# Gated mixer of a two-block transformer: gate rows spread by one product a head, squares added on GpSimd, roots of three heads a block later

## The chip, the cores and the metric

The kernel runs on one core of one Trainium2 chip. Five engines work beside each other, each in the order of its own queue, and are tied together by semaphores: TensorE (PE in the profile; its weight loads are PEld) multiplies matrices into eight PSUM banks, VectorE (DVE) and ScalarE (ACT) do the elementwise work, GpSimd (POOL) does a few elementwise products and sums in SBUF, and SyncE (SP) issues the loads of the weights. The metric is the device time of one execution in microseconds; lower is better.

## The reference, cut to what matters

The program computes two transformer blocks of two layers each, all in float32, for 256 tokens of width 1024. The change lies in one sublayer of it, the gated mixer (mLSTM) that begins the second block. Its reference, cut:

```python
def mlstm_mixer(h, w_in, b_gate, head_gain, w_out):     # 4 heads, key width 128, value width 256
    q, k, v, o, gates = jnp.split(h @ w_in, [...], axis=-1)
    gates = 15 * jnp.tanh((gates + b_gate) / 15)
    ig, lf = gates[..., :4], jax.nn.log_sigmoid(gates[..., 4:])
    def step(carry, inp):                                # over chunks of the tokens
        b = jnp.cumsum(lfb, axis=-1)
        log_d = jnp.where(causal, b[..., :, None] - b[..., None, :] + igb[..., None, :], -jnp.inf)
        m_t = jnp.maximum(jnp.max(log_d, axis=-1), b + m[..., None])
        s = jnp.einsum('bhtd,bhsd->bhts', qb, kb) * jnp.exp(log_d - m_t[..., None])
        ...
        h_out = num / jnp.maximum(jnp.abs(den), jnp.exp(-m_t))[..., None]
    hs = rms_norm_2(hs, head_gain)                       # over the 256 values of a head
    return (hs * jax.nn.sigmoid(o)).reshape(B, S, 1024) @ w_out
```

## The kernel before

Activations stand with features on the partitions and the 256 tokens along the free axis. Every dense product is made of blocks in one long list (PLAN): a block has 128 output features and eight chunks of 128 input features, and each chunk takes three one-pass products (fp32r), because float32 operands are split into a high part rounded to fp32r and the low rest: high by high, low by high, high by low. So a block is 24 products of 128x256. The weights of a block come by DMA into RAW; ACT copies them to WH (`act_split`, three blocks ahead), DVE subtracts to get WL (`dve_split`, two blocks ahead), and PE waits for WL of a block before it begins it (`pe_block`).

The mixer (`pe_mlstm`, `act_mlstm`, `dve_mlstm`, `pool_mlstm`) runs one gate block and then 24 blocks n = 0 to 23, six a head: j = n mod 6 is 0 for keys, 1 for queries, 2 and 3 for values, 4 and 5 for the output gate o. Six more blocks (m = 0 to 5, keys of the next sublayer) and then the output projection mlo follow. Between the blocks each engine does small steps of a head's core: `ml_cores(n)` lists the pairs (head h, step k) with k = n - 6h - 6, so the core of head h begins when block 6(h+1) is done, while the blocks of the next head run. All four engines go through the same list, and the order of the code is the order of each queue:

- Gate steps (`*_gate_core`, n = 0 to 4): the gates of the four heads stand as four rows; DVE and ACT make of them gt[0:4, 4, :] (the running maximum) and gt[0:4, 5, :] (with the cumulated forget gate added).
- k = 0: PE spreads the two rows of head h over all 128 partitions of bank 3 with two float32 products against a column of the identity, and multiplies keys by queries into bank 4. DVE makes the log of the decay (two instructions), ACT takes exp, POOL masks, DVE multiplies by the scores: this last one is signalled as `dm[h]`.
- k = 2: PE waits for `dm[h]` and makes numerator (bank 5) and denominator (bank 6). ACT takes |den| and the squares of the numerator's two halves; DVE takes the maximum with the floor and its scaled square (`dsq`).
- k = 3: PE adds the two squares and the floor's square over the partitions with three float32 products against ones into bank 7 (`SUMS`); ACT (`act_table`) makes the rough root with Ln and Exp, for which the table LOGS is loaded.
- k = 4: DVE refines the root (`dve_newton`, three instructions) and scales the numerator (two instructions, `hg`); POOL multiplies by the output gate (`hgo`).
- k = 5: ACT and DVE split the result into ASH and ASL (`act_part`, `dve_part`), the input of mlo.

Around these, for j = 4 and 5, DVE evicts the block's o into TMP, ACT takes tanh of it (table EXPS, loaded if another is in), and DVE, which waits for this tanh in its queue, makes the gate SO. From n = 10 to 17 DVE also scales a part of another sublayer's memory tokens (`dve_mem_root`), and from n = 12 to 19 ACT and DVE split one (`act_mem`, behind the cores of the same n, and `dve_mem`).

The helpers at L133 to L191 (matmul L142, activation L151, table load L158, tensor_tensor L161, scalar_tensor_tensor L173) record every instruction, so the rows name the helper's line; the tile names tell the steps apart. gt, E3, KQ, SO and HH are parts of SCR.

Of the kernel before, what the change touches and what calls it, by code (L numbers as in the profile page):

```python
# [201 lines left out]
def build_program(nc, cpack, xin, memin, W, out):  # L202
    with ExitStack() as ctx:
# [1838 lines left out]

        at[0] = base
        gt = carve(6, T2)
        KQ = carve(2, 2, T2)
        vtk2 = carve(2, 2, 256)
        RT = carve(2)
# [3 lines left out]
        SO = carve(2, 2, T2)  # L2051
        HH = carve(2, 2, T2)
        ga, gd, gp = sig("gate_act"), sig("gate_dve"), sig("gate_pe")
        gzero = sig("gate_rows_cleared")
        mtanh, so = sig("o_tanh"), sig("o_gate")
        rtp, rtc = sig("ml_root_turned"), sig("ml_root_on_rows")
        bb_, scr, num, den = sig("b_ps"), sig("ml_scores"), sig("num_ps"), sig("den_ps")
# [2 lines left out]

        def ml_cores(n):

            return [(h, n - 6 * h - 6) for h in range(4) if n - 6 * h - 6 in (0, 2, 3, 4, 5)]


        def pe_gate_core(q, k):
# [10 lines left out]
        def pe_ml_core(q, h, k):  # L2077
            s = h % 2
            E = E3[:, s, :]
            if k == 0:  # L2080
                sel = cc("ident", h, 1).broadcast_to([128, 128])
                q.wait_ge(*gd["bm"])
                if h:
                    q.wait_ge(*eb[h - 1])
                    q.wait_ge(*dm[h - 1])
                else:
                    q.wait_ge(*gd["wk"])
                q.matmul(banks[3][:, 0:256], sel, gt[:, 4, :], True, True)
                q.matmul(banks[3][:, 256:512], sel, gt[:, 5, :], True, True).then_inc(*bb_(h))
                key, qry = KQ[:, s, 0, :], KQ[:, s, 1, :]  # L2090
                q.wait_ge(*evd[AT["mlin", 0, 6 * h + 1]])
                if not h:
                    q.wait_ge(*rtc["ml"])
                q.matmul(banks[4][:, 0:256], key[:, 0:128], qry, True, True)
                q.matmul(banks[4][:, 256:384], key[:, 128:256], qry[:, 128:256], True, True).then_inc(*scr(h))
            elif k == 2:
                bn, bd = banks[5], banks[6]
                q.wait_ge(*dm[h])
                q.wait_ge(*eva[AT["mlin", 0, 6 * h + 3]])
                if h:  # L2100
                    q.wait_ge(*hg[h - 1])
                for c in range(2):
                    q.matmul(bn[:, 256 * c:256 * c + 256], vtk2[:, s, 0, 128 * c:128 * c + 128], E[:, 0:256], True,
                             False, True)
                    t = q.matmul(bn[:, 256 * c + 128:256 * c + 256], vtk2[:, s, 1, 128 * c:128 * c + 128], E[:, 256:384],
                                 False, True, True)
                t.then_inc(*num(h))
                if h:
                    q.wait_ge(*ab[h - 1])
                q.matmul(bd[:, 0:256], cc("ones"), E[:, 0:256], True, False, True)  # L2110
                q.matmul(bd[:, 128:256], cc("ones"), E[:, 256:384], False, True, True).then_inc(*den(h))
            elif k == 3:
                key = "ml", h
                q.wait_ge(*(rms["ml", h - 1] if h else rms["mem"]))
                for c in range(2):
                    q.wait_ge(*square[key, c])
                    q.matmul(SUMS[:, 0:T2], cc("ones"), SQ[:, 2 * s + c, 0:T2], c == 0, False)
                q.wait_ge(*dsq[h])
                q.matmul(SUMS[:, 0:T2], cc("ones"), SQ[:, 4 + s, 0:T2], False, True).then_inc(*summed(key))

        def pe_mlstm(q):
            xs = hn_chunks("ml")
# [24 lines left out]
        def act_gate_core(q, k):  # L2147
            if k == 0:
                q.table(EXPS)
                q.wait_ge(*gd["biased"])  # L2150
                q.activation(gt[0:64, 0, :], gt[0:64, 0, :], ACT.Tanh, 1.0 / 15).then_inc(*ga("tanh"))
            elif k == 1:
                q.wait_ge(*gd["f"])
                q.activation(gt[0:4, 2, :], gt[0:4, 1, :], ACT.Abs).then_inc(*ga("abs"))
                q.wait_ge(*ga["abs"])
                q.activation(gt[0:4, 2, :], gt[0:4, 2, :], ACT.Exp, -1.0).then_inc(*ga("exp"))
                q.wait_ge(*ga["exp"])
                q.activation(gt[0:4, 2, :], gt[0:4, 2, :], ACT.Ln, 1.0, cc("one", 0, 1, 0, 4)).then_inc(*ga("ln"))

        def act_ml_core(q, h, k):  # L2160
            s = h % 2
            E = E3[:, s, :]
            if k == 0:
                q.wait_ge(*de[h, 1])
                q.activation(E, E, ACT.Exp, -1.0).then_inc(*ee(h))
                if h > 1:
                    q.wait_ge(*mxn[h - 2])
                q.activation(EBm[:, s, :], banks[3][:, 256:512], ACT.Exp, -1.0).then_inc(*eb(h))
            elif k == 2:
                q.wait_ge(*den[h])  # L2170
                if h:
                    q.wait_ge(*dsq[h - 1])
                q.activation(TMP[:, 4, 0:T2], banks[6][:, 0:256], ACT.Abs).then_inc(*ab(h))
                q.wait_ge(*num[h])
                for c in range(2):
                    q.activation(SQ[:, 2 * s + c, 0:T2], banks[5][:, 256 * c:256 * c + 256],
                                 ACT.Square).then_inc(*square(("ml", h), c))
            elif k == 3:
                act_table(q, ("ml", h), row(RG0 + s, T2), T2, 256, hg[h - 2] if h > 1 else None, 0.0)
            elif k == 5:  # L2180
                act_part(q, "ml", h, ASH[:, 2 * h:2 * h + 2, 0:T2], HH[:, s], use[AT["down1", 2, 7]], hgo[h])

        def act_mlstm(q):
# [38 lines left out]
        def dve_gate_core(q, k):  # L2222
            g = [gt[0:4, i, :] for i in range(6)]
            one = cc("onerow", 0, 256, 0, 4)
            if k == 0:
                q.wait_ge(*evd[AT["gate", 0, 0]])
                q.ts(gt[0:64, 0, :], gt[0:64, 0, :], cc("gatb", 0, 1, 0, 64), ALU.add).then_inc(*gd("biased"))
            elif k == 1:
                q.wait_ge(*rtp["ml"])
                q.copy(RT[:, :], banks[4][:, 0:256].rearrange("p (t c) -> p t c", t=2)[:, :, 0]).then_inc(*rtc("ml"))  # L2230
                q.wait_ge(*ga["tanh"])
                q.ts(gt[0:64, 0, :], gt[0:64, 0, :], 15.0, ALU.mult).then_inc(*gd("capped"))
                q.wait_ge(*gd["capped"])
                q.copy(g[1], gt[32:36, 0, :]).then_inc(*gd("f"))
            elif k == 2:
                q.wait_ge(*ga["ln"])
                q.stt(g[1], g[1], 0.0, g[2], ALU.min, ALU.subtract).then_inc(*gd("log_f"))
                q.wait_ge(*gd["log_f"])
                q.scan(g[3], one, g[1], 0.0, ALU.mult, ALU.add).then_inc(*gd("b"))
                q.wait_ge(*gd["b"])  # L2240
                q.tt(g[2], g[0], g[3], ALU.subtract).then_inc(*gd("w"))
                q.wait_ge(*gd["w"])
                q.wait_ge(*gzero[0])
                q.scan(g[4], one, g[2], 0.0, ALU.mult, ALU.max).then_inc(*gd("m"))
                q.wait_ge(*gd["m"])
                q.tt(g[5], g[3], g[4], ALU.add).then_inc(*gd("bm"))
            elif k == 4:
                q.wait_ge(*gp["w"])
                q.copy(wkt[:, :, :], banks[3][:, 0:8].rearrange("p (i h) -> p i h", i=2)).then_inc(*gd("wk"))

        def dve_ml_core(q, h, k):
# [15 lines left out]
            elif k == 2:  # L2267
                q.wait_ge(*ab[h])
                q.wait_ge(*eb[h])
                q.tt(dn, dn, EBm[:, s, :], ALU.max).then_inc(*mxn(h))  # L2270
                q.wait_ge(*mxn[h])
                q.stt(SQ[:, 4 + s, 0:T2], dn, 2e-6, dn, ALU.mult, ALU.mult).then_inc(*dsq(h))
            elif k == 4:
                r = row(RG0 + s, T2)
                dve_newton(q, ("ml", h), r, SUMS[:, 0:T2], 256, rough["ml", h], 0.0)
                q.wait_ge(*rms["ml", h])
                if h > 1:
                    q.wait_ge(*al["ml", h - 2])
                for c in range(2):
                    t = q.stt(H[:, c, :], banks[5][:, 256 * c:256 * c + 256], cc("hg", 2 * h + c, 1), r, ALU.mult, ALU.mult)  # L2280
                t.then_inc(*hg(h))
            elif k == 5:
                q.wait_ge(*hgo[h])
                dve_part(q, "ml", h, ASL[:, 2 * h:2 * h + 2, 0:T2], H, ASH[:, 2 * h:2 * h + 2, 0:T2])

# [44 lines left out]
        def pool_mlstm(q):  # L2330
            def core(n):
                for h, k in ml_cores(n):
                    s = h % 2
                    E = E3[:, s, :]
                    if k == 0:
                        q.wait_ge(*ee[h])
                        q.tt(E, E, cc("m384"), ALU.mult).then_inc(*em(h))
                    elif k == 4:
                        q.wait_ge(*hg[h])
                        q.wait_ge(*so[h, 5])  # L2340
                        q.tt(HH[:, s], HH[:, s], SO[:, s], ALU.mult).then_inc(*hgo(h))

            q.mset(gt[:, 4:6, :], 0.0).then_inc(*gzero(0))
            for n in range(24):
                core(n)
                if n < 8:
# [793 lines left out]
```

## Time and profile before

| | us |
|---|---|
| median of 3 runs | 1684.92 |
| lowest and highest | 1684.12, 1685.75 |
| the profiled execution's own time | 1685.0 |
| its span, first to last instruction | 1683.2 |
| PE busy in the span | 1636.7 |
| DVE busy | 1172.2 |
| ACT busy | 955.5 |
| POOL busy | 365.5 |

The mixer's 24 blocks and the cores lie between about 815 and 925 us of the span. A row of a timeline gives the start in the span, the duration, the engine, the line, the operation, output and inputs, and in brackets how long the engine was idle before it and who ended that. A PE row's duration includes the time through the array, so products that follow each other overlap: the pace is the distance of the starts.

### The profile page before, as it was taken

Reading aid. Unit: us, or ns where it says so; the run is one execution under the profiler, and the core shown is the slowest. Engines: PE = TensorE matmul, PEld = TensorE weight load, DVE = VectorE, ACT = ScalarE, POOL = GpSimd, SP = SyncE. Lnnn points to the kernel's source line nnn. Section 1 sums busy time; section 2 is a strip of 40 time slices with the busy share of each in tenths; the row PEclk is TensorE's granted clock in tenths of the full one; section 3 lists DMA queues with packets and bytes.
Section 4 is the critical chain, followed back from the end, with each engine's and each line's share of the span. In section 5 each row is a group of like instructions: output and inputs, shape, how many; then the busy total and the mean of one; then the engine's idle time right before and its main releaser. Section 6 shows DMA issues by size and latency. Waiting matters only on the chain.

```text
span 1683.2 us, 32480 instructions
## 1 busy us (share of the span) xinstructions
PE 1636.7 (97%) x13066; PEld 1580.2 (94%) x13066; DVE 1172.2 (70%) x1967; ACT 955.5 (57%) x1741; POOL 365.5 (22%) x335
## 2 busy tenths in 40 slices
PE   7999999999999999999999999999999999999997
PEld 6998889999997889999999999999999998899996
DVE  7999987555567765555776656766688867576666
ACT  6677775544455666444756545644466765454443
POOL 0100011243351222444501202000251121100025
PEclk9999999999999999999999999999999999999999
DMA  5433334555542246555534534555564444445553
GB/s 196 138 117 110 121 107 137 167 173 185 173 136 82 76 137 202 188 184 188 168 128 161 178 124 154 172 171 183 181 192 152 138 143 133 139 136 167 182 183 110
DMA packets 76325, 257.26 MB, mean 153 GB/s; under 512 B 8464, under 2 KB 12560, under 8 KB 76048
## 3 DMA queue, kind: packets, MB, share of 16 engines
q1 hardware_dynamic: 76176, 255.19, 47.3%
q8 instruction: 104, 1.70, 0.4%
q14 instruction: 45, 0.37, 0.1%
HBM read 254.11 MB, written 1.05 MB: 152 GB/s over the span
## 4 chain that ended last, share of the span: by engine, by line
PE 77%; DVE 10%; ACT 6%; issue 4%; POOL 2%; DMA 0%; POOLq 0%; DVEq 0%; SPq 0%; ACTq 0%
PE pb L142 76%; DVE WL L161 3%; DVE TMP L173 2%; ACT SCR L151 2%; DVE SCR L173 2%; POOL X L161 1%; PE pb L145 1%; ACT WH L151 1%; ACT L158 1%; DVE SCR L161 1%; POOL SQ L161 1%; ACT ASH L151 1%; ACT TMP L151 0%; DVE HNL L173 0%; ACT SCR L152 0%
## 5 line engine op out<-in xcount | busy, mean ns | idle before, releaser
L161 DVE TENSOR_TENSOR WL<-RAW,WH 128x1024 fp32r<-128x1024 f32 (+4 forms) x514 | 605.1, 1179 | 17.1 <-ACT WH L151 16.9
L151 ACT ACTIVATE WH<-RAW 128x1024 fp32r<-128x1024 f32 (+4 forms) x514 | 507.6, 989 | 146.1 <-PE pb L142 143.5
L142 PE MATMUL pb<-HNH,WH 128*128 128x256 f32 (+1 forms) x1992 | 576.8, 290 | 6.3 <-issue 2.4
L142 PE MATMUL pb<-HNH,WL 128*128 128x256 f32 (+1 forms) x1992 | 565.1, 284 | 0.0
L142 PE MATMUL pb<-HNL,WH 128*128 128x256 f32 (+1 forms) x1992 | 564.9, 284 | 0.0
L142 PE MATMUL pb<-ASH,WH 128*128 128x256 f32 (+1 forms) x1560 | 449.2, 288 | 7.4 <-DVE WL L161 4.1
L142 PE MATMUL pb<-ASH,WL 128*128 128x256 f32 (+1 forms) x1560 | 443.2, 284 | 0.0
L142 PE MATMUL pb<-ASL,WH 128*128 128x256 f32 (+1 forms) x1560 | 442.6, 284 | 0.0
L142 PEld LDWEIGHTS pb<-HNH,WH 128*128 128x128 f32 x1992 | 375.8, 189 | 14.5 <-issue 4.9
L142 PEld LDWEIGHTS pb<-HNH,WL 128*128 128x128 f32 x1992 | 376.2, 189 | 0.0
L142 PEld LDWEIGHTS pb<-HNL,WH 128*128 128x128 f32 x1992 | 374.6, 188 | 1.2
L142 PEld LDWEIGHTS pb<-ASH,WH 128*128 128x128 f32 x1560 | 295.5, 189 | 12.0 <-issue 3.5
L142 PEld LDWEIGHTS pb<-ASH,WL 128*128 128x128 f32 x1560 | 295.4, 189 | 0.0
L142 PEld LDWEIGHTS pb<-ASL,WH 128*128 128x128 f32 x1560 | 294.7, 189 | 0.6
L161 POOL TENSOR_TENSOR SQ<-SQ 128x256 f32<-128x256 f32 (+1 forms) x61 | 80.1, 1314 | 213.8 <-ACT SQ L151 213.8
L142 PE MATMUL pb<-SCR 128*64 128x128 f32 (+10 forms) x880 | 120.4, 316 | 5.3 <-ACT SCR L151 2.5
L161 POOL TENSOR_TENSOR SCR<-SCR,TMP 128x256 f32<-128x256 f32 x46 | 56.5, 1229 | 309.9 <-DVE TMP L161 309.9
L161 DVE TENSOR_TENSOR ASL<-TMP,ASH 128x256 fp32r<-128x256 f32 (+1 forms) x108 | 46.5, 430 | 109.1 <-ACT ASH L151 109.1
L161 POOL TENSOR_TENSOR SCR<-SCR 128x512 f32<-128x512 f32 (+2 forms) x36 | 42.7, 1196 | 341.5 <-ACT SCR L151 231.8
L161 POOL TENSOR_TENSOR X<-X,TMP 128x272 f32<-128x272 f32 (+1 forms) x64 | 96.3, 1505 | 79.4 <-DVE TMP L161 79.4
L142 PEld LDWEIGHTS pb<-SCR 128*64 128x64 f32 (+4 forms) x880 | 90.0, 161 | 24.8 <-issue 7.9
L151 ACT ACTIVATE ASH<-TMP 128x256 fp32r<-128x256 f32 (+1 forms) x108 | 45.6, 422 | 117.1 <-DVE TMP L161 67.5
(158 smaller groups left out, 1805.6 us busy)
## 6 DMA issues: line engine op xcount, KB each, us to landing
RAW<-in_w_gu SPq DMA_DIRECT2D x88, 512.0 KB, 4.2
RAW<-in_w_up SPq DMA_DIRECT2D x64, 512.0 KB, 4.3
RAW<-in_w_down SPq DMA_DIRECT2D x64, 512.0 KB, 3.8
RAW<-in_w_ssd SPq DMA_DIRECT2D x48, 512.0 KB, 3.7
RAW<-in_w_xkv SPq DMA_DIRECT2D x32, 512.0 KB, 4.1
RAW<-in_w_mlin SPq DMA_DIRECT2D x24, 512.0 KB, 3.8
RAW<-in_w_fd SPq DMA_DIRECT2D x32, 384.0 KB, 3.1
RAW<-in_w_sbqkv SPq DMA_DIRECT2D x24, 512.0 KB, 3.7
```

Of the source, the lines that this page charges most:

```text
L142: return self.eng.matmul(o, l, r, start=start, stop=stop, skip_group_check=skip) if self.eng else Nothing()
L145: return self.eng.transpose(o, i, ident) if self.eng else Nothing()
L151: return self.eng.activation(o, i, f, bias=bias, scale=scale)
L158: self.eng.preload_act_table_set(name)
L161: return self.eng.tensor_tensor(o, a, b, op) if self.eng else Nothing()
L173: return self.eng.scalar_tensor_tensor(out=o, in0=a, scalar=s, in1=b, op0=op0, op1=op1)
```

## The change

The two gate rows of all heads are split once: ACT rounds them to fp32r into a new tile GS (partitions 0 to 3) at n = 3, and DVE puts the rest onto partitions 32 to 35. At k = 0 one fp32r product of 512 columns against a selector that has a one in row h and in row 32 + h (RSEL, there already) spreads both rows. At k = 2, POOL adds the second half's square to the first, and then the floor's square to that; the sum over the partitions is then one float32 product in place of three. For heads 0 to 2 the steps from this sum on (PE's sum, ACT's root with its tables, DVE's refinement and scaling, POOL's gate, the split) stand one block later in every queue (`later`); for head 3 they stay where they were. The diff, cut to the changed lines:

```diff
@@ -2042,6 +2042,7 @@
         gt = carve(6, T2)
+        GS = sb("GS", [128, 2 * T2], F32R)
         KQ = carve(2, 2, T2)
@@ -2051,7 +2052,8 @@
         ga, gd, gp = sig("gate_act"), sig("gate_dve"), sig("gate_pe")
-        gzero = sig("gate_rows_cleared")
+        gzero, gsh = sig("gate_rows_cleared"), sig("gate_rows_high")
+        hadd = sig("head_squares_added")
         mtanh, so = sig("o_tanh"), sig("o_gate")
@@ -2060,7 +2062,11 @@
-            return [(h, n - 6 * h - 6) for h in range(4) if n - 6 * h - 6 in (0, 2, 3, 4, 5)]
+            return [(h, n - 6 * h - 6) for h in range(4) if n - 6 * h - 6 in (0, 2, 3, 4, 5, 6)]
+
+        def later(h):
+
+            return 1 if h < 3 else 0
@@ -2078,15 +2084,13 @@
             if k == 0:
-                sel = cc("ident", h, 1).broadcast_to([128, 128])
-                q.wait_ge(*gd["bm"])
+                q.wait_ge(*gd["low"])
                 if h:
...
                     q.wait_ge(*gd["wk"])
-                q.matmul(banks[3][:, 0:256], sel, gt[:, 4, :], True, True)
-                q.matmul(banks[3][:, 256:512], sel, gt[:, 5, :], True, True).then_inc(*bb_(h))
+                q.matmul(banks[3][:, :], RSEL[:, h:h + 1].broadcast_to([128, 128]), GS[:, :], True, True).then_inc(*bb_(h))
                 key, qry = KQ[:, s, 0, :], KQ[:, s, 1, :]
@@ -2109,14 +2113,11 @@
                 q.matmul(bd[:, 128:256], cc("ones"), E[:, 256:384], False, True, True).then_inc(*den(h))
-            elif k == 3:
+            elif k == 3 + later(h):
                 key = "ml", h
                 q.wait_ge(*(rms["ml", h - 1] if h else rms["mem"]))
-                for c in range(2):
-                    q.wait_ge(*square[key, c])
-                    q.matmul(SUMS[:, 0:T2], cc("ones"), SQ[:, 2 * s + c, 0:T2], c == 0, False)
-                q.wait_ge(*dsq[h])
-                q.matmul(SUMS[:, 0:T2], cc("ones"), SQ[:, 4 + s, 0:T2], False, True).then_inc(*summed(key))
+                q.wait_ge(*hadd[h, 1])
+                q.matmul(SUMS[:, 0:T2], cc("ones"), SQ[:, 2 * s, 0:T2], True, True).then_inc(*summed(key))
@@ -2156,6 +2157,10 @@
                 q.activation(gt[0:4, 2, :], gt[0:4, 2, :], ACT.Ln, 1.0, cc("one", 0, 1, 0, 4)).then_inc(*ga("ln"))
+            elif k == 3:
+                q.wait_ge(*gd["bm"])
+                q.wait_ge(*gzero[0])
+                q.activation(GS[0:4, :], gt[0:4, 4:6, :].rearrange("p a b -> p (a b)"), ACT.Copy).then_inc(*gsh(0))
@@ -2170,14 +2175,16 @@
                     q.wait_ge(*dsq[h - 1])
+                if h > 1:
+                    q.wait_ge(*summed["ml", h - 2])
                 q.activation(TMP[:, 4, 0:T2], banks[6][:, 0:256], ACT.Abs).then_inc(*ab(h))
...
                                  ACT.Square).then_inc(*square(("ml", h), c))
-            elif k == 3:
+            elif k == 3 + later(h):
                 act_table(q, ("ml", h), row(RG0 + s, T2), T2, 256, hg[h - 2] if h > 1 else None, 0.0)
-            elif k == 5:
+            elif k == 5 + later(h):
                 act_part(q, "ml", h, ASH[:, 2 * h:2 * h + 2, 0:T2], HH[:, s], use[AT["down1", 2, 7]], hgo[h])
@@ -2240,10 +2247,13 @@
                 q.wait_ge(*gd["w"])
-                q.wait_ge(*gzero[0])
                 q.scan(g[4], one, g[2], 0.0, ALU.mult, ALU.max).then_inc(*gd("m"))
...
                 q.tt(g[5], g[3], g[4], ALU.add).then_inc(*gd("bm"))
+            elif k == 3:
+                q.wait_ge(*gsh[0])
+                q.tt(GS[32:36, :], gt[0:4, 4:6, :].rearrange("p a b -> p (a b)"), GS[0:4, :].bitcast(F32),
+                     ALU.subtract).then_inc(*gd("low"))
             elif k == 4:
@@ -2269,8 +2279,10 @@
                 q.wait_ge(*mxn[h])
+                if h > 1:
+                    q.wait_ge(*hadd[h - 2, 1])
                 q.stt(SQ[:, 4 + s, 0:T2], dn, 2e-6, dn, ALU.mult, ALU.mult).then_inc(*dsq(h))
-            elif k == 4:
+            elif k == 4 + later(h):
                 r = row(RG0 + s, T2)
@@ -2279,7 +2291,7 @@
                 t.then_inc(*hg(h))
-            elif k == 5:
+            elif k == 5 + later(h):
                 q.wait_ge(*hgo[h])
@@ -2335,12 +2347,20 @@
                         q.tt(E, E, cc("m384"), ALU.mult).then_inc(*em(h))
-                    elif k == 4:
+                    elif k == 2:
+                        d = SQ[:, 2 * s, 0:T2]
+                        for c in range(2):
+                            q.wait_ge(*square[("ml", h), c])
+                        q.tt(d, d, SQ[:, 2 * s + 1, 0:T2], ALU.add).then_inc(*hadd(h, 0))
+                        q.wait_ge(*hadd[h, 0])
+                        q.wait_ge(*dsq[h])
+                        q.tt(d, d, SQ[:, 4 + s, 0:T2], ALU.add).then_inc(*hadd(h, 1))
+                    elif k == 4 + later(h):
                         q.wait_ge(*hg[h])
...
-            q.mset(gt[:, 4:6, :], 0.0).then_inc(*gzero(0))
+            q.mset(GS[:, :].bitcast(F32), 0.0).then_inc(*gzero(0))
             for n in range(24):
...
                 if n < 8:
```

## Rows read from the trace of the kernel before

**Rows 1.** The page, its first part: busy time, share of the span, instructions.
```profile
PE 1636.7 (97%) x13066; PEld 1580.2 (94%) x13066; DVE 1172.2 (70%) x1967; ACT 955.5 (57%) x1741; POOL 365.5 (22%) x335
```

**Rows 2.** Busy time by stretch: length, then each engine's busy us and instructions, clock, DMA.
```profile
865.40:889.10 23.70, 22.52 (x172) 21.51 (x171) 19.11 (x37) 14.91 (x28) 2.33 (x2) 1.00 0.40 134
889.10:911.00 21.90, 21.90 (x172) 21.42 (x172) 15.04 (x25) 14.81 (x24) 3.06 (x2) 1.00 0.44 146
```

**Rows 3.** Timeline of PE: its longest wait between 815 and 925 us.
```profile
886.11 0.36 PE L142 MATMUL pb<-WH,HNH 128*128 128x256 f32 x1 [0.90 <-DVE WL L161]
```

**Rows 4.** Timeline of PE: gate rows and scores of head 1, sums of head 1.
```profile
858.19 1.02 PE L142 MATMUL pb<-SCR,cp 128*128 128x256 f32 x4
859.05 0.82 PE L142 MATMUL pb<-SCR 128*128 128x256 f32 x4
...
870.37 1.46 PE L142 MATMUL pb<-SQ,cp 128*128 128x256 f32 x6
```

**Rows 5.** Groups by form, whole span: busy us, mean ns of one | idle before.
```profile
L161 DVE TENSOR_TENSOR WL<-RAW,WH 128x1024 fp32r<-128x1024 f32 x426 | 534.6, 1257 | 14.2 <-ACT WH L151 14.1
L142 PE MATMUL pb<-HNL,WH 128*128 128x256 f32 x1352 | 380.3, 281 | 0.0
...
L142 PE MATMUL pb<-WH,ASL 128*128 128x512 f32 x8 | 3.2, 395 | 0.0
```

**Rows 6.** Timeline of DVE: two evictions of mlo's blocks, one block apart.
```profile
928.66 0.42 DVE L176 COPY SCR<-pb 128x256 f32<-128x256 f32 x1 [1.28 <-PE pb L142]
...
931.50 0.42 DVE L176 COPY SCR<-pb 128x256 f32<-128x256 f32 x1 [1.28 <-PE pb L142]
```

**Rows 7.** Timelines: DVE's log of the decay, head 1; PE's numerators of heads 1, 2, 3.
```profile
862.60 0.74 DVE L168 TENSOR_SCALAR SCR<-pb,SCR 128x256 f32<-128x256 f32 x2
...
865.48 1.58 PE L142 MATMUL pb<-SCR 128*128 128x256 f32 x8
...
889.10 1.58 PE L142 MATMUL pb<-SCR 128*128 128x256 f32 x8
...
910.99 1.47 PE L142 MATMUL pb<-SCR 128*128 128x256 f32 x8
```

**Rows 8.** Timeline of ACT, head 2: load of LOGS, next weights, tanh after EXPS.
```profile
895.05 1.28 ACT L158 ACT_TABLE_LOAD   x1
...
897.09 1.05 ACT L151 ACTIVATE WH<-RAW 128x1024 fp32r<-128x1024 f32 x1
...
899.45 0.42 ACT L151 ACTIVATE TMP<-TMP 128x256 f32<-128x256 f32 x1
```

**Rows 9.** Timeline of DVE: eviction, first root step, weights (head 0); a wait (head 1).
```profile
852.71 0.42 DVE L173 SCALAR_TENSOR_TENSOR TMP<-pb,Rbuf 128x256 f32<-128x256 f32 x1 [1.58 <-PE pb L142]
...
853.83 0.42 DVE L173 SCALAR_TENSOR_TENSOR TMP<-pb,Rbuf 128x256 f32<-128x256 f32 x1
...
856.39 2.32 DVE L161 TENSOR_TENSOR WL<-RAW,WH 128x1024 fp32r<-128x1024 f32 x1
...
873.90 0.43 DVE L161 TENSOR_TENSOR ASL<-SCR,ASH 128x256 fp32r<-128x256 f32 x1 [1.35 <-ACT ASH L151]
```

**Rows 10.** Timelines: POOL's add of squares, beside DVE's weights and alone.
```profile
801.02 1.76 DVE L161 TENSOR_TENSOR WL<-RAW,WH 128x1024 fp32r<-128x1024 f32 x1
...
801.66 1.72 POOL L161 TENSOR_TENSOR SQ<-SQ 128x256 f32<-128x256 f32 x1
...
825.48 0.74 POOL L161 TENSOR_TENSOR SQ<-SQ 128x256 f32<-128x256 f32 x1 [11.26 <-ACT SQ L151]
```

**Rows 11.** Timelines of head 3: squares on ACT, DVE's root, POOL's gate, DVE's split.
```profile
913.44 0.66 ACT L151 ACTIVATE SQ<-pb 128x256 f32<-128x256 f32 x2
...
918.56 0.42 DVE L173 SCALAR_TENSOR_TENSOR TMP<-pb,Rbuf 128x256 f32<-128x256 f32 x1 [1.83 <-ACT Rbuf L151]
...
920.90 2.20 POOL L161 TENSOR_TENSOR SCR<-SCR 128x512 f32<-128x512 f32 x1 [11.52 <-DVE SCR L173]
...
923.98 0.69 DVE L161 TENSOR_TENSOR ASL<-SCR,ASH 128x512 fp32r<-128x512 f32 x1 [2.03 <-ACT ASH L151]
```

## The prediction

> **What bounds the kernel now.** I read the page first: PE is busy for 97% of the span [rows 1], so a product less should be time less. Then the busy time by stretch, because only the mixer changes: between the numerators of heads 1 and 2 (865.4 to 889.1) PE has 22.5 of 23.7 us and DVE 19.1, between those of heads 2 and 3 PE has all 21.9 and DVE 15.0 [rows 2]. PE's timeline shows where most of the missing 1.2 us went: 0.90 for one WL, that is for DVE, which was late with its splits [rows 3]. Last, the timelines around `dm[h]`, the product that k = 2 waits for. For head 1, DVE began the log of the decay at 862.60, though PE's rows and scores stood from about 859.6 on [rows 4, 7]: DVE was behind with its queue. From there to PE's numerator it takes 865.48 - 862.60 = 2.88 us (two DVE instructions, exp, mask, product), and PE had nothing left to do before it. So in this stage PE is full, and the queue of DVE runs so close behind that a numerator starts when `dm` lands. What PE saves counts only if `dm` comes sooner too. The three starts 865.48, 889.10 and 910.99 are my marks [rows 7].
>
> **What PE saves.** One float32 product of 256 columns: the two of the gate rows go from 858.19 to 859.05 [rows 4], 0.43 us each. An fp32r product has the pace of a block: 24 of them in 931.50 - 928.66 = 2.84 us [rows 6], 0.118 each; with 512 columns it lasts 395 - 281 = 114 ns longer [rows 5], so 0.23. Gate rows: 0.86 - 0.23 = 0.63 a head. Sums: one product in place of three (a record of 1.46 us with its way through the array [rows 4]), 2 x 0.43 = 0.86 a head. Four heads: 4 x 1.49 = 6.0 us. No DMA is added, moved or removed; SP's queue waits for WL only, as before.
>
> **What the split of the rows costs.** At n = 3, ACT's copy and DVE's subtraction of 4x512 are two instructions of some 0.6 to 0.7 us (DVE's 128x512 took 0.69 [rows 11]). Behind ACT's copy wait a square, the next WH and a tanh, behind DVE's a WL. PE asks for the result only after block 6, some 5 us later, and both engines still have gaps of 0.4 to 0.7 us a block there. I set it at nothing; uncovered it is 1.3.
>
> **What the move costs.** For heads 0 to 2, ACT loads LOGS and makes Ln and Exp behind the tanh of j = 4 instead of ahead of it. From the load of LOGS to the next tanh, which needs EXPS again, it takes 899.45 - 895.05 = 4.40 us with the WH between [rows 8]. A block is 2.84, so the tanh of j = 5 becomes late, and in DVE's queue stands behind it: the gate SO, then the root (three instructions), the scaling (two) and the memory step, 856.39 - 853.83 = 2.56 us in all [rows 9], the last of them 0.4, the WL of the block after next, and from the next block on a keys' eviction 0.34, the split 0.61 and the log of the decay of the next head, which is the start of `dm`. Who waits for DVE: PE, for WL and for `dm`.
>
> Mark 1 (865.48). Block 10 ended 0.2 before its eviction at 852.71 [rows 9], at 852.5. PE comes there 0.63 and 1.29 earlier (head 0's sums now stand behind block 10): 850.6. Counted from it: eviction to 0.6, tanh to 1.1, LOGS to next tanh 4.4 and that tanh 0.4, so 5.9; SO to 6.15; root and scaling to 8.3; memory step 8.7; WL 10.95, if POOL's gate product, which starts as the scaling ends, lengthens it as now (856.39: 2.32 us against a mean of 1.26 [rows 5, 9]), or 9.85 if not; eviction and split to 11.9 or 11.2; then 2.88: 14.8 or 14.1. So the numerator starts at 864.7 to 865.4, and with 0.3 for POOL's adds beside the WL before block 10 up to 865.7. Most like the row of now: 865.4, a gain of 0.1 (0.8 gain to 0.2 loss). Of 1.9 us that PE was ahead, about all is lost at DVE.
>
> Mark 2 (889.10, 23.6 us after mark 1). DVE works without a gap to 7.0 after the mark, as now; there it waited 1.35 us for ACT's split behind table, Ln and Exp [rows 9], and that wait goes. WL to 8.5, I take 8.8 with the adds; eviction and tanh to 9.7; now `act_mem` stands behind the root as well, so the next tanh ends 4.4 + 0.3 + 0.4 later, at 14.8; SO 15.0, root and scaling 17.2, memory step 17.6, its split 17.95, WL beside POOL's gate 20.2, eviction and split 21.1, and 2.88: 24.0. Loss 0.4. Without the disturbance by POOL and the adds it is 22.7 (gain 0.9), with as much again 24.8 (loss 1.2). PE would be there after 21.
>
> Mark 3 (910.99, 21.9 after mark 2). No memory steps any more, so PE's blocks set the start: block 22 ends 7.7 after the mark (numerators 2.04, two blocks). Eviction and tanh to 8.8, next tanh to 13.6, SO 13.9, root and scaling 16.05, POOL's gate 1.5 to 2.2 ([rows 11] has 2.20), ACT's and DVE's split 0.6 each, 2.88: 21.7 to 22.4. I take 22.1: loss 0.2 (0.2 gain to 0.5 loss).
>
> Head 3's end. PE reaches the sums 4.8 us after mark 3 (numerators, one block). The squares are done at 913.44 + 0.66 = 914.10 [rows 11], 3.1 after; then POOL adds twice, 0.74 each alone or 1.72 beside DVE's WL [rows 10]: done at 4.7 to 6.7, and PE, which has only this wait in front of it, stands for up to 1.9. DVE splits weights just then, so I take 1.2 each: 5.6. With one sum of 0.43 PE goes on at 6.05 instead of 6.1 as now. What follows gives back little even if the adds are quick: the table load that is now ahead of Ln ends 6.7 after the mark, and the split of head 3 (923.98 + 0.61 [rows 11]) is needed by mlo's seventh chunk, which PE now reaches at 6.1 + 2 x 2.84 + 2.1, some 924.9. So 0.3 gain to 1.0 loss; I take 0.1 loss.
>
> **Two rules beside these rows.** A WL beside an add took 1.76 us and the add 1.72, against means of 1.26 and 0.74 alone [rows 5, 10]. The Trainium skill (SBUF — State Buffer, on the two physically separate sides) says that DVE, in an operation with two SBUF inputs, and GpSimd hold their shared ports by an exclusive lock for a whole instruction; by that rule each new add can hold a WL up for its whole length, or be held up for one. The rows agree in sign, not in size: both slowed at once. A table load takes 1.28 us [rows 8]. The Trainium skill (ScalarE: Activation LUTs, what ACT_TABLE_LOAD costs) puts it near 2.7, an estimate by which each of three moved roots, with two loads, would cost 2.8 more and the time would be 1694; the row decides.
>
> **The sum.** -0.1 + 0.4 + 0.2 + 0.1 = +0.6 us, with bounds -0.8 - 0.9 - 0.2 - 0.3 = -2.2 and +0.2 + 1.2 + 0.5 + 1.0 = +2.9. After mlo has begun PE is full and everything shifts alike. Against the profiled execution's own 1685.0 (span 1683.2 and 1.8 around it; the median, 1684.92, is the same within 0.1): 1685.6, own range 1682.8 to 1687.9. About 0.2%, 3.4 us, is what a measurement of this kernel can tell from no change.
>
> **Rivals.** (a) PE's savings go through. For it: 97% and full stretches [rows 1, 2], and that DVE is idle for 31% of the second stretch. It needs DVE's new waits to vanish, so that `dm` comes 1.5 us a head sooner. Then 6.0 come off: 1679.0. Against it: the 4.40 us between the tables, which stand in one queue with both tanhs [rows 8]. Chance 0.15. (b) Between: the late tanh costs one head only, the last, and the other two keep 1.5 us each: 1685.6 - 3.0 = 1682.6. Chance 0.08. (c) Slower, by POOL's adds: two more instructions a head beside DVE's splits. The price is 0.5 to 1.1 us of DVE an add (1.76 and 2.32 against the mean of 1.26 [rows 5, 9, 10]), so 3.0 to 6.4 for the six adds of heads 0 to 2 above my sum, about 1690. It decides where DVE has no gap to take it up, which is so for 7 us after mark 1, where both adds of head 1 fall; against it, the mean WL of the whole span, other POOL work beside it included, is 1.26, and the stretch after mark 2 has room [rows 2]. Chance 0.13. (The lock rule above is this rival's.) (d) The change does not do what it says: a 512-column product at the float32 pace would cost 0.63 more a head on PE; PE waits for `dm` there anyway, so it gives my forecast again.
>
> **How the numbers follow.** Forecast 0.64, (a) 0.15, (b) 0.08, (c) 0.13. Predicted: 1685.6. The range 1681.0 to 1689.0 leaves out (a) and the upper part of (c), 0.2 in all. Faster by over 0.2% (under 1681.6): (a) and a third of (b), 0.18; slower (over 1688.3): most of (c) and the forecast's edge, 0.14; the rest 0.68.
>
> **What would show it.** Right: a 512-column record of about 0.4 us for the gate rows; two SQ records a head on PE in place of six; DVE idle for ACT's tanh by 1 to 2 us at j = 5 of heads 0 to 2, and PE waits for WL or `dm` that add up to about 6 us between 850 and 916. Wrong: DVE without these waits and PE as full as before (a), or WL beside POOL's adds at 1.8 to 2.3 us in most blocks (c).

## The result and the profile after

The changed kernel takes 1690.24 us (median of 6 runs, 1687.62 to 1691.57) against 1685.34 for the kernel before (6 runs, 1684.12 to 1686.39): a ratio of 1.0027 with a 95% interval of 1.0017 to 1.0038. It is 4.9 us slower where 0.6 was forecast, outside the range of 1681.0 to 1689.0. The profiled execution took 1691.32 us, its span 1689.5.

The page answers to [rows 1]: PE's busy time has not fallen, though four heads have 6 us of products less.

```profile
PE 1636.7 (97%) x13038; PEld 1579.3 (93%) x13038; DVE 1177.1 (70%) x1968; ACT 959.2 (57%) x1744; POOL 372.7 (22%) x343
```

Between profiled executions the mixer's block 0 begins at 813 to 819 us, whatever was changed behind it. So I compare stretches by their length. "The mixer" is from the first product of block 0 to the first product behind head 3's sums. PE's timeline, the kernel before, then the changed one:

```profile
815.31 0.47 PE L142 MATMUL pb<-HNH,WH 128*128 128x256 f32 x1
...
916.91 0.47 PE L142 MATMUL pb<-ASH,WH 128*128 128x256 f32 x1
```

```profile
816.62 0.47 PE L142 MATMUL pb<-HNH,WH 128*128 128x256 f32 x1
...
858.17 0.40 PE L142 MATMUL pb<-GS,RSEL 128*128 128x512 f32 x1
...
863.79 0.36 PE L142 MATMUL pb<-WH,HNH 128*128 128x256 f32 x1 [1.73 <-DVE WL L161]
...
867.38 0.48 PE L142 MATMUL pb<-SCR 128*128 128x256 f32 x1 [0.52 <-DVE SCR L173]
...
888.38 0.55 PE L142 MATMUL pb<-WH,HNH 128*128 128x256 f32 x1 [3.24 <-DVE WL L161]
...
892.66 0.59 PE L142 MATMUL pb<-SCR 128*128 128x256 f32 x2
...
915.25 1.19 PE L142 MATMUL pb<-SCR 128*128 128x256 f32 x2 [2.10 <-DVE SCR L173]
...
918.90 0.36 PE L142 MATMUL pb<-ASH,WH 128*128 128x256 f32 x1
...
922.92 0.46 PE L142 MATMUL pb<-SQ,cp 128*128 128x256 f32 x1 [0.93 <-POOL SQ L161]
...
923.24 0.47 PE L142 MATMUL pb<-ASH,WH 128*128 128x256 f32 x1
```

The mixer took 101.60 us before and takes 106.62 now: 5.02 more, as much as the medians differ by (4.90). The two profiled spans differ by 6.3; the other 1.3 us lies ahead of block 0. PE waits 1.73 + 0.52 + 3.24 + 2.10 + 0.93 = 8.52 us in the mixer (before: 1.2, of which [rows 3] has 0.90). That is 7.3 more for 6.0 saved, 1.3 of the 5.0. Most of the rest is in the third view, busy time by stretch with the granted clock (the eighth column, ahead of the DMA share; 1.00 is 2.4 GHz, 0.50 is 1.2):

```profile
885.00:888.00 3.00, 0.14 (x2) 0.00 (x0) 3.00 (x4) 0.63 (x1) 1.44 (x1) 1.00 0.00 1
888.00:891.00 3.00, 2.62 (x12) 2.65 (x13) 1.82 (x5) 1.15 (x4) 0.54 (x1) 0.50 0.49 169
912.00:915.00 3.00, 1.14 (x10) 0.94 (x8) 1.47 (x4) 1.86 (x4) 0.87 (x1) 1.00 0.18 68
915.00:918.00 3.00, 2.75 (x9) 2.39 (x10) 2.46 (x3) 1.37 (x3) 0.00 (x0) 0.55 0.23 60
```

After its two longest waits PE works at half clock for some us. The block behind the wait of 3.24 took 892.66 - 888.38 = 4.28 us instead of 2.84, and head 3's numerators and denominators 918.90 - 915.25 = 3.65 instead of 1.89. In these rows PE counts as busy, so its busy time hides the loss.

DVE's timeline shows where the waits come from, as [rows 9] did before:

```profile
855.54 0.43 DVE L173 SCALAR_TENSOR_TENSOR TMP<-pb,Rbuf 128x256 f32<-128x256 f32 x1
858.57 0.29 DVE L168 TENSOR_SCALAR SCR<-TMP 128x256 f32<-128x256 f32 x1 [2.61 <-ACT TMP L151]
...
871.76 0.85 DVE L173 SCALAR_TENSOR_TENSOR SQ<-TMP 128x256 f32<-128x256 f32 x1
...
872.93 0.96 DVE L161 TENSOR_TENSOR ASL<-SCR,ASH 128x256 fp32r<-128x256 f32 x1
...
880.16 0.42 DVE L161 TENSOR_TENSOR ASL<-SCR,ASH 128x256 fp32r<-128x256 f32 x1 [1.76 <-ACT ASH L151]
...
882.84 0.30 DVE L168 TENSOR_SCALAR SCR<-TMP 128x256 f32<-128x256 f32 x1 [0.79 <-ACT TMP L151]
...
906.24 0.30 DVE L168 TENSOR_SCALAR SCR<-TMP 128x256 f32<-128x256 f32 x1 [2.04 <-ACT TMP L151]
```

Three waits for the second tanh (2.61, 0.79, 2.04; in the kernel before 0.48 at each head) and one for ACT's split of memory tokens behind the root (1.76). The row of head 0 in the kernel before:

```profile
859.52 0.29 DVE L168 TENSOR_SCALAR SCR<-TMP 128x256 f32<-128x256 f32 x1 [0.48 <-ACT TMP L151]
```

ACT's timeline of head 0 has the reason, two loads between the tanhs; compare [rows 8]:

```profile
853.30 0.42 ACT L151 ACTIVATE TMP<-TMP 128x256 f32<-128x256 f32 x1 [0.94 <-DVE TMP L173]
853.73 1.28 ACT L158 ACT_TABLE_LOAD   x1
...
856.83 1.28 ACT L158 ACT_TABLE_LOAD   x1
858.12 0.42 ACT L151 ACTIVATE TMP<-TMP 128x256 f32<-128x256 f32 x1
```

### The profile page after: what moved, and what is told of

Its sections match the earlier page's. It is cut to its first block, busy times and chain, and to the rows that moved or that the text cites. A ratio compares the mean times of both kernels' runs of the same rounds, so it can differ in the third digit from the quotient of the medians.

```text
span 1689.5 us, 32445 instructions
## 1 busy us (share of the span) xinstructions
PE 1636.7 (97%) x13038; PEld 1579.3 (93%) x13038; DVE 1177.1 (70%) x1968; ACT 959.2 (57%) x1744; POOL 372.7 (22%) x343
## 4 chain that ended last, share of the span: by engine, by line
PE 74%; DVE 11%; ACT 7%; issue 4%; POOL 2%; DMA 1%; POOLq 0%; SPq 0%; DVEq 0%; ACTq 0%
PE pb L142 73%; DVE WL L161 3%; DVE TMP L173 2%; DVE SCR L173 2%; ACT SCR L151 2%; ACT L158 1%; POOL X L161 1%; ACT WH L151 1%; PE pb L145 1%; DVE SCR L161 1%; POOL SQ L161 1%; ACT TMP L151 1%; ACT ASH L151 1%; ACT Rbuf L151 0%; ACT SCR L152 0%
## 5 line engine op out<-in xcount | busy, mean ns | idle before, releaser
L161 POOL TENSOR_TENSOR SQ<-SQ 128x256 f32<-128x256 f32 (+1 forms) x69 | 87.6, 1270 | 238.6 <-ACT SQ L151 237.1
```

The lines of the kernel that those rows point to most:

```text
L161: return self.eng.tensor_tensor(o, a, b, op) if self.eng else Nothing()
```

## The experiments

Theory: the move makes the second tanh late, DVE's queue stands behind it, PE waits for DVE, and after the longest waits its clock falls. Rivals: POOL's adds cost the time by themselves; the clock has nothing to do with it. Medians and ratios are against the kernel before on the same chip; the mixer is read from each profile as above.

| kernel | mixer, us | median, us | ratio, 95% interval |
|---|---|---|---|
| before | 101.60 | 1685.1 to 1685.3 | |
| changed | 106.62 | 1690.24 | 1.0027 (1.0017 to 1.0038) |
| not moved | 104.84 | 1687.58 | 1.0016 (1.0007 to 1.0025) |
| root ahead of the gate | 99.31 | 1682.81 | 0.9986 (0.9977 to 0.9995) |
| four products of no use | 105.06 | 1689.78 | 1.0034 (1.0021 to 1.0047) |
| eleven products of no use | 104.36 | 1687.74 | 1.0013 (1.0005 to 1.0022) |
| rows only | 100.34 | 1683.35 | 0.9990 (0.9981 to 0.9999) |
| move only | 103.03 | 1685.84 | 1.0004 (0.9995 to 1.0013) |
| adds only | 106.14 | 1688.83 | 1.0021 (1.0012 to 1.0030) |
| rows and move, no adds | 102.40 | 1686.05 | 1.0005 (0.9996 to 1.0015) |
| no tables between | 98.96 | 1682.17 | 0.9986 (0.9977 to 0.9995) |
| root and memory split ahead | 97.11 | 1680.93 | 0.9977 (0.9968 to 0.9985) |

### The root ahead of DVE's wait for the tanh

```diff
                 elif j > 3:
...
                     q.stt(TMP[:, j % 2, 0:T2], b, 0.5, R, ALU.mult, ALU.mult).then_inc(*evd(i))
+                    if j == 5 and h:
+                        dve_ml_core(q, h - 1, 5)
                     q.wait_ge(*mtanh[h, j])
...
                 for x, k in ml_cores(n):
-                    dve_ml_core(q, x, k)
+                    if k != 5:
+                        dve_ml_core(q, x, k)
```

> The changed kernel, but in DVE's queue the root and the scaling of a moved head stand ahead of its wait for the second tanh instead of behind it; ACT, PE and POOL are unchanged. Theory (the wait for the tanh in DVE's queue is what makes the next head late): 2.1, 0.9 and 2.0 us less at the three numerators, PE's waits fall to 1 us or less, the clock stays full, 1681 to 1683. Rival (DVE is late by its own work and by POOL's adds): the wait is filled by other waits, 1688 to 1690.

Measured 1682.81, a mixer of 99.31: 7.3 us less than the changed kernel, by nothing but the order of two steps in one queue. ACT is as before; its tanh is as late, but DVE now has work to do meanwhile. What is left is DVE's wait for the memory split, behind it a wait of PE, and behind that one fall of the clock (to 0.54 over three us):

```profile
877.23 0.42 DVE L161 TENSOR_TENSOR ASL<-SCR,ASH 128x256 fp32r<-128x256 f32 x1 [1.77 <-ACT ASH L151]
```

```profile
884.54 0.55 PE L142 MATMUL pb<-WH,HNH 128*128 128x256 f32 x1 [2.36 <-DVE WL L161]
```

```profile
885.00:888.00 3.00, 3.00 (x17) 3.00 (x17) 1.47 (x5) 1.98 (x5) 0.87 (x1) 0.54 0.49 175
```

So the expectation held in the total; its "1 us or less" for PE's waits and its full clock failed at head 2.

### No tables between the two tanhs

```diff
-                    q.table(EXPS)
+                    q.table(LOGS)
...
-                    q.activation(TMP[:, 2 + j % 2, 0:T2], TMP[:, j % 2, 0:T2], ACT.Tanh).then_inc(*mtanh(h, j))
+                    q.activation(TMP[:, 2 + j % 2, 0:T2], TMP[:, j % 2, 0:T2], ACT.Exp).then_inc(*mtanh(h, j))
```

> The changed kernel with Exp in place of tanh at j = 4 and 5, so that one table serves it together with Ln and Exp and no table is loaded between the two tanhs; the output gates are wrong by it, the work is otherwise the same. Theory (the two loads of 1.28 us make the second tanh late): DVE's waits for it fall from 2.6, 0.8 and 2.0 us to about 0.5 each, as before the change, PE's waits fall to 1 us or less and the clock stays; the mixer takes 97 to 98.5 us against 106.6 (1680.5 to 1682). Rival (the place of the root in DVE's queue is late whatever ACT does): 102 or more.

98.96 us and 1682.17, both just over the ranges. The clock stays at 1.00 in the mixer, but PE's longest wait is 1.54 us, at head 2, where 1 or less was expected. DVE's waits for ACT at j = 5 are 0.48 us for all three heads, as in the kernel before:

```profile
854.18 0.30 DVE L168 TENSOR_SCALAR SCR<-TMP 128x256 f32<-128x256 f32 x1 [0.48 <-ACT TMP L151]
...
876.73 0.30 DVE L168 TENSOR_SCALAR SCR<-TMP 128x256 f32<-128x256 f32 x1 [0.48 <-ACT TMP L151]
...
897.99 0.29 DVE L168 TENSOR_SCALAR SCR<-TMP 128x256 f32<-128x256 f32 x1 [0.48 <-ACT TMP L151]
```

The two runs show the same link from both ends: with the tables gone, or with DVE not standing behind them, the mixer is 7.3 to 7.7 us shorter. The run without tables takes away more than the move added, because loads that the kernel before had around its roots go too (eight of the changed mixer's ten loads at L158 are gone, where the kernel before has eight); the run with the other order changes nothing else.

### The changed kernel, not moved

```diff
         def later(h):
 
-            return 1 if h < 3 else 0
+            return 0
```

> The changed kernel with the sums and roots of heads 0 to 2 put back one block (no move), rows and adds kept. Theory (the move costs the time: the root's tables make the second tanh late, DVE waits for it, PE waits for DVE, and after the longest waits PE's clock falls): DVE's waits of 2 us for tanh go, PE's waits stay below 2 us each (the adds are waited for, as at head 3), the clock stays at full, 1682 to 1685. Rival (POOL's adds beside DVE's weights cost the time): 1688 or more.

1687.58, and the mixer 104.84: neither. With rows and adds in place the move costs 1.8 us of the mixer, but without it the adds are waited for at each head: 2.73, 1.29, 1.25 and 0.92 us, 6.2 in all for 3.4 us of sums saved. I had taken the wait at head 3 for all heads; at head 0 the second add follows a `dsq` that is late behind the memory norm's root. After the 2.73 the clock fell again, to 0.72 over six us:

```profile
849.53 0.45 PE L142 MATMUL pb<-SQ,cp 128*128 128x256 f32 x1 [2.73 <-POOL SQ L161]
```

```profile
843.00:849.00 6.00, 3.80 (x30) 3.52 (x28) 3.91 (x7) 3.49 (x8) 2.20 (x2) 1.00 0.33 87
849.00:855.00 6.00, 5.47 (x32) 5.45 (x33) 1.87 (x2) 3.03 (x4) 0.39 (x1) 0.72 0.58 175
```

### Products of no use in the waits

```diff
+                    if n == 20:
+                        q.wait_ge(*ab[1])
+                        for _ in range(7):
+                            q.matmul(banks[6][:, 0:256], cc("ones"), cc("m384", 0, 256), True, True)
                     pe_v_rows(q, (i, i + 1), xs, j - 2)
...
                 for h, k in ml_cores(24 + m):
+                    if (h, k) == (3, 2):
+                        q.wait_ge(*ab[2])
+                        for _ in range(4):
+                            q.matmul(banks[6][:, 0:256], cc("ones"), cc("m384", 0, 256), True, True)
                     pe_ml_core(q, h, k)
```

A first run had the seven products in a branch that n = 20 does not take, so only the four before head 3's numerators ran:

> The changed kernel with eleven products more on PE, of no use, into a free bank: seven (3.0 us) just before the block for whose WL PE waits 3.24 us, four (1.7 us) just before the numerators of head 3, for which it waits 2.10. Theory (after a wait PE works at half clock for some us): the waits are filled, the clock stays at 2.4 GHz, 3 us less than the changed kernel, 1686.5 to 1688. Rival (the clock has nothing to do with the waits, or costs nothing): no gain, 1690 to 1693.

It gave 105.06 for the mixer, 1.6 less than the changed kernel, all at head 3's end; the median, 1689.78, is only 0.5 less and misses the range. At head 2 the wait was 3.27 and the clock fell as before. With the seven in place:

> As the run with the eleven products of no use, but with the seven now really on PE's queue ahead of the block whose WL it waits for (in the run before, these seven stood in a branch that this block does not take, and only the four ran). Theory (PE is at half clock for some us after its waits of 3.24 and 2.10 us): both waits are filled, the clock stays at 2.4 GHz, numerators of head 2 0.7 us and all behind head 3's 1.7 us sooner: the mixer, from block 0 to the first product behind head 3's sums, takes 104.2 us in place of 106.6 (101.6 in the kernel before), 2.4 us less than the changed kernel. Rival (the half clock is not set by the wait): no gain at head 2, and 105.1 as with the four alone.

104.36 and 1687.74: 2.3 us of the mixer and 2.5 of the median, by eleven products more. DVE sets the starts as before (889.86 and 912.55 are 24.59 and 22.69 behind the numerators before them), and the work behind them runs at full clock: head 3's numerators and denominators take 914.55 - 912.55 = 2.00 us, not 3.65.

```profile
889.86 0.48 PE L142 MATMUL pb<-SCR 128*128 128x256 f32 x1 [0.52 <-DVE SCR L173]
...
912.55 0.70 PE L142 MATMUL pb<-SCR 128*128 128x256 f32 x2 [0.38 <-DVE SCR L173]
...
914.55 0.36 PE L142 MATMUL pb<-ASH,WH 128*128 128x256 f32 x1
```

### One part at a time

Rows only is the kernel before with the hunks on GS and RSEL; move only the one with `later`; adds only the one with `hadd`, where the three sums become

```diff
-                for c in range(2):
-                    q.wait_ge(*square[key, c])
-                    q.matmul(SUMS[:, 0:T2], cc("ones"), SQ[:, 2 * s + c, 0:T2], c == 0, False)
-                q.wait_ge(*dsq[h])
-                q.matmul(SUMS[:, 0:T2], cc("ones"), SQ[:, 4 + s, 0:T2], False, True).then_inc(*summed(key))
+                q.wait_ge(*hadd[h, 1])
+                q.matmul(SUMS[:, 0:T2], cc("ones"), SQ[:, 2 * s, 0:T2], True, True).then_inc(*summed(key))
```

> The kernel before with the split gate rows alone: one fp32r product of 512 columns a head, three sums and no move. Theory (PE's saving counts only where PE and not DVE sets the start of a numerator): 0.63 us for each head at most, of which heads 1 and 2 give back part, 1.0 to 2.5 us less than before, 1682.5 to 1684.5. Rival (the split at n = 3 or the 512-column product costs as much as it saves): 1685 or more.

100.34 and 1683.35: 1.3 us less in the mixer and 1.9 in the median, as expected, of the 2.5 that PE saves.

> The kernel before with the move alone: sums, roots and splits of heads 0 to 2 one block later, but three float32 sums on PE, no adds on POOL, and the gate rows as before. Theory (the late tanh sets DVE, and DVE the numerators): DVE waits 2 us for tanh at heads 0 and 2 as in the changed kernel; PE, 1.5 us a head later, waits less, 0.5 to 1.7 us, its clock stays; the mixer takes 102.5 to 103.3 us, 1 to 2 us more than before (1686 to 1687). Rival (the move is harmless, the adds do the damage): 101.6 or less.

103.03: the move costs 1.4 us where PE is not early, and the clock stays at 1.00 in all stretches of six us from 834 to 930. DVE waits 1.17 us for the tanh at heads 0 and 2, not the 2 that were expected, and PE's waits are 0.45 to 0.85. The median, 1685.84, cannot be told from the kernel before (0.9995 to 1.0013).

> The kernel before with POOL's adds alone: one sum on PE in place of three, gate rows and places as before. The run with rows and adds and without the move had PE waits for POOL of 2.73, 1.29, 1.25 and 0.92 us at the sums, and half clock after the first. Theory: the same waits here; 0.86 a head saved, 6.2 waited, the clock falls once: the mixer takes 104.5 to 106 us, 1688 to 1690. Rival (rows and adds disturb each other at n = 3, adds alone are cheap): 101 to 102.

106.14, just over the range, and 1688.83: waits for POOL of 2.73, 1.26, 1.22 and 0.91 us, clock down to 0.77 in one stretch of six us. In the mixer the adds alone do nearly as much harm as the whole change.

> The changed kernel without POOL's adds: three float32 sums again, gate rows and move kept. Theory (the adds beside DVE's weights cost DVE 0.75 and 0.95 us in heads 0 and 1, and the saved sums only lengthen PE's waits until its clock falls): PE 1.3 us a head later, its waits 2 us or less, the clock stays, the mixer takes 102.0 to 102.8 us (1685 to 1686). Rival (the adds are harmless, the saved sums count): 106 or more.

102.40 and 1686.05. Leaving the adds out of the changed kernel gives back 4.2 us of the mixer: PE's waits are 0.29, 0.54, 1.46, 0.52 and 1.24, and the clock stays. Two products more on PE a head, and the kernel is faster. Its marks:

```profile
814.46 0.47 PE L142 MATMUL pb<-HNH,WH 128*128 128x256 f32 x1
...
864.49 1.58 PE L142 MATMUL pb<-SCR 128*128 128x256 f32 x8 [0.54 <-DVE SCR L173]
...
888.13 1.58 PE L142 MATMUL pb<-SCR 128*128 128x256 f32 x8 [0.52 <-DVE SCR L173]
...
910.83 1.58 PE L142 MATMUL pb<-SCR 128*128 128x256 f32 x8 [1.24 <-DVE SCR L173]
...
916.86 0.47 PE L142 MATMUL pb<-ASH,WH 128*128 128x256 f32 x1
```

### A version that beats both

To the root ahead of the gate comes ACT's memory split of n = 16 ahead of the moved root:

```diff
+                if n == 16:
+                    act_mem(q, "mem0", n - 12)
                 for x, k in ml_cores(n):
                     act_ml_core(q, x, k)
...
-                if 12 <= n < 20:
+                if 12 <= n < 20 and n != 16:
                     act_mem(q, "mem0", n - 12)
```

> The changed kernel with DVE's root and scaling ahead of its wait for the second tanh, and with ACT's split of the memory tokens at n = 16 ahead of the moved root instead of behind it (DVE waited 1.76 us for it). Theory (what is left of DVE's lateness at head 2 is this wait; PE's wait there, 2.36 us, falls below 1 and the clock stays): 2 to 3 us less than with the root alone, the mixer takes 96.5 to 97.5 us, 1680 to 1681. Rival (another wait takes its place): 99 us, 1682.5.

97.11 and 1680.93, 4.35 us faster than the kernel before on the same chip and 9.3 faster than the changed one. Its longest wait on PE is 0.93, for POOL's adds at head 3; the one that was 3.24 is

```profile
882.84 0.35 PE L142 MATMUL pb<-WH,HNH 128*128 128x256 f32 x1 [0.85 <-DVE WL L161]
```

## Why the prediction was wrong

The late tanh and what stands behind it came as forecast; two terms of the sum did not. The clock was set at nothing: a wait of PE was priced as its own length, and the work at half clock behind it was left out (2.3 us). And POOL's adds were set too low (0.3 us at head 1, and at head 0 in the upper bound alone; by the marks they cost 0.95 and 0.73). By its steps, in us against before:

| step | forecast, bounds | changed | with the two waits filled | rows and move, no adds |
|---|---|---|---|---|
| block 0 to mark 1 | -0.1 (-0.8 to +0.2) | +0.59 | +0.59 | -0.14 |
| mark 1 to mark 2 | +0.4 (-0.9 to +1.2) | +1.66 | +0.97 | +0.02 |
| mark 2 to mark 3 | +0.2 (-0.2 to +0.5) | +0.70 | +0.80 | +0.81 |
| head 3's end | +0.1 (-0.3 to +1.0) | +2.07 | +0.40 | +0.11 |
| sum | +0.6 | +5.02 | +2.76 | +0.80 |

- What PE saves: right. The gate rows take 0.24 us from start to start, and head 0's numerators start 27.23 us after block 0 instead of 27.85, 0.62 sooner. The split at n = 3 cost nothing that shows there, though DVE's part of it took 1.16 us, not 0.6 to 0.7.
- The late tanh: right. DVE was to stand for it by 1 to 2 us at heads 0 to 2; 2.61, 0.79 and 2.04 are in the trace, and taking their cause or their effect away gives back 7 us, the clock's share included. DVE also waits for `act_mem` (1.76), which the sum had only as a later tanh. PE's waits were to add up to about 6 us between 850 and 916; they add up to 7.6 there, 8.5 with the one at head 3's sums.
- The clock: missing. "PE stands" was counted once, as the time it stands. Filling the two longest waits gave back 2.3 us of the mixer; the columns "changed" and "with the two waits filled" differ by it. I had PE standing for up to 1.9 us at one place in my own sum and did not ask what it does to the clock. The Trainium skill (TensorE: Matmul & The Clock Gate, Part 1, the HAM clock gate) says that PE's clock is gated to half after the array has been idle; the trace agrees (0.50 behind the wait of 3.24).
- The adds: the term was mis-sized. At head 0 the two WL before block 10 took 2.90 us where the kernel before took 2.35, behind a maximum of 0.98 in place of 0.42, so that DVE began them 33.4 us behind block 0, as before (33.5), though the numerators were 0.62 ahead. At head 1 the floor's square took 0.85 and a split 0.96, both 0.42 to 0.43 before: 0.95 us. POOL's adds run beside them; the changed kernel, then the kernel before:

```profile
870.74 1.59 POOL L161 TENSOR_TENSOR SQ<-SQ 128x256 f32<-128x256 f32 x1 [4.00 <-ACT SQ L151]
...
872.75 0.84 POOL L161 TENSOR_TENSOR SQ<-SQ 128x256 f32<-128x256 f32 x1 [0.43 <-DVE SQ L173]
```

```profile
869.86 0.43 DVE L173 SCALAR_TENSOR_TENSOR SQ<-TMP 128x256 f32<-128x256 f32 x1
...
870.60 0.42 DVE L161 TENSOR_TENSOR ASL<-SCR,ASH 128x256 fp32r<-128x256 f32 x1
```

The table's last two columns show it: the adds cost 0.73 us at the first step, 0.95 at the second, nothing at the third and 0.29 at head 3's end. The third step came out 0.6 above the forecast without them too; POOL's gate product took 2.21 us there, the upper end, where I took the middle, which is about half of it; the rest stays open.
- Slips in the working. The terms named for the earliest mark 1 add up to 10.8 and not 11.2, so that bound was a gain of 1.2. "As much again" at mark 2 is 25.3 and not 24.8, a loss of 1.7; the 1.66 that was measured lies inside it. And [rows 10] was read too simply: the WL of 1.76 us lay beside two adds, one of which had begun ahead of it, so it is no price for one add:

```profile
800.79 0.91 POOL L161 TENSOR_TENSOR X<-X,TMP 128x256 f32<-128x256 f32 x1 [0.24 <-DVE TMP L161]
```

- The rivals: (c) had the number, about 1690, in part by luck, because it priced only DVE's time. The adds cost 4.22 us of the mixer (106.62 against 102.40). By the table 1.96 of it is lateness at the steps, as (c) has it, less than its 3.0 to 6.4; the other 2.26 is the clock, which in these runs falls in the mixer only in kernels with the adds. (a) stood on DVE's waits vanishing; they vanish when the order in its queue and in ACT's is changed, and in that last version three quarters of PE's saving come through (4.5 of 6.0 in the mixer). (b) had two heads keep 1.5 us each, and none did. (d) is out by the 0.24 us of the gate rows.

What stays open: how the fall of the clock is spread over executions. The changed kernel's runs differ by 4 us and their mean granted clock goes from 0.991 to 0.995 with it. Some falls lie outside the mixer: around 243 and 550 us in the profiles of both kernels, and at 42 us in the changed kernel's alone, before any changed code; which waits make it fall in which execution was not tried. The last version without POOL's adds was not tried either.

## What to carry to other kernels

When work is moved behind a step in one queue, write down what each other queue has standing behind that step's result: here a table load on ACT, moved by one block, was a wait in DVE's queue and a late weight on PE, and changing the order of two steps in DVE's queue turned a loss of 4.9 us into a gain of 2.5. Time saved on a full engine whose start is set by another becomes waiting, and on TensorE waiting can cost twice: count the wait, then look at the granted clock in the stretch behind it. Adds given to GpSimd to spare TensorE two products a head cost more than they saved, with the sum one block behind the squares (4.5 us of the mixer, the adds only) and two blocks behind (4.2, the changed kernel against rows and move).

## What the runs showed of the hardware

TensorE's clock fell to half after waits of 2.10, 2.36, 2.73 and 3.24 us and not after those of 1.76 and less that these runs have in the mixer; eleven products of no use in two such waits made the kernel 2.5 us faster. A float32 add of 128x256 on GpSimd took 0.74 us alone [rows 10] and 0.84 to 1.59 in the changed mixer, and three of VectorE's instructions of 0.42 to 0.43 us took 0.85 to 0.98 beside one. A table load on ScalarE took 1.28 us in every row.
